# Adding up the expert rows of the next token tile ahead of the present tile's row norm, in an encoder block with experts

**Profiler page.** The page is one execution under the profiler, slowest core; times in us unless marked ns, Lnnn a source line. Parts: engine busy times, 40 slices in busy tenths (PEclk is TensorE's granted clock), DMA queues, the critical chain, the costliest instruction groups (busy, mean ns, idle before and its releaser), DMA issues.

```text
span 2254.7 us, 32659 instructions
## 1 busy us (share of the span) xinstructions
PE 2048.2 (91%) x12909; PEld 1646.9 (73%) x12909; DVE 1661.7 (74%) x1744; ACT 1192.3 (53%) x1055; POOL 188.9 (8%) x223
## 2 busy tenths in 40 slices
PE   6898899998998999877999999999999999999980
PEld 5777777777665887755888787778787788787760
DVE  3666677767666333359888989888989898998974
ACT  4333333332344222325676777777777777777751
POOL 1111111110000000001010101000101001010002
PEclk8999999998999999878999999999999999999995
DMA  4111111110112235226999999999999999999965
GB/s 116 30 39 39 39 39 39 39 30 2 48 42 71 71 94 192 101 103 242 333 380 367 370 377 364 367 359 375 365 387 361 379 370 375 376 382 371 363 245 196
DMA packets 165073, 498.04 MB, mean 221 GB/s; under 512 B 11959, under 2 KB 85815, under 8 KB 132183
## 3 DMA queue, kind: packets, MB, share of 16 engines
q1 hardware_dynamic: 153463, 454.82, 55.6%
q0 software_dynamic: 6912, 25.17, 3.0%
q10 hardware_dynamic: 4608, 16.78, 1.8%
HBM read 475.76 MB, written 20.97 MB: 220 GB/s over the span
## 4 chain that ended last, share of the span: by engine, by line
PE 37%; DVE 27%; DMA 23%; ACT 7%; issue 6%; SPq 0%; DVEq 0%; POOL 0%; POOLq 0%; ACTq 0%
PE ps L675 35%; DMA arena<-in_w_gate_up_dram 15%; DVE w L2130 15%; DMA arena<-in_w_down_dram 7%; ACT w L1547 6%; DVE xs L2337 1%; DVE xgT L2222 1%; DVE arena L2209 1%; PE ps L1078 1%; DVE arena L1830 1%; DVE cols_lo L1680 1%; DVE actT L2226 0%; DVE arena L1803 0%; DVE arena L2240 0%; DVE arena L1731 0%
## 5 line engine op out<-in xcount | busy, mean ns | idle before, releaser
L2130 DVE TENSOR_TENSOR w<-arena,w 128x2048 fp32r<-128x2048 f32 x384 | 869.8, 2285 | 136.0 <-ACT w L1547 135.1
L1547 ACT ACTIVATE w<-arena 128x2048 fp32r<-128x2048 f32 x384 | 734.3, 1917 | 338.2 <-DMA arena<-in_w_gate_up_dram 216.9
L675 PE MATMUL ps<-w,xgT 128*128 128x512 f32 x3072 | 724.7, 394 | 2.0 <-DVE w L2130 1.9
L675 PEld LDWEIGHTS ps<-w,xgT 128*128 128x128 f32 x3072 | 573.2, 189 | 142.0 <-issue 17.0
L675 PE MATMUL ps<-w,actT 128*128 128x512 f32 x1536 | 366.7, 396 | 26.3 <-DVE w L2130 11.4
L675 PEld LDWEIGHTS ps<-w,actT 128*128 128x128 f32 x1536 | 287.2, 190 | 93.7 <-DVE w L2130 20.2
L616 POOL TENSOR_TENSOR waited<-ones 128x1 f32<-128x1 f32 x65 | 49.9, 768 | 1489.2 <-PE ps L1179 1012.3
L675 PE MATMUL ps<-hT_hi,cols_lo 128*128 128x512 f32 x480 | 140.4, 393 | 0.0
L675 PE MATMUL ps<-arena 64*64 64x64 f32 (+4 forms) x1056 | 120.3, 286 | 2.0 <-DVE arena L2018 1.1
L1369 ACT ACTIVATE pw_c<-ps 128x512 f32<-128x512 f32 x40 | 23.9, 597 | 154.7 <-PE ps L675 154.7
L675 PE MATMUL ps<-hT_hi,whi 128*128 128x512 f32 x352 | 102.6, 432 | 1.9 <-ACT whi L1290 1.9
(11 more groups left out here) (290 smaller groups left out, 2347.3 us busy)
## 6 DMA issues: line engine op xcount, KB each, us to landing
arena<-in_w_gate_up_dram SPq DMA_DIRECT2D x256, 1024.0 KB, 7.1
arena<-in_w_down_dram SPq DMA_DIRECT2D x128, 1024.0 KB, 7.0
arena<-in_w_in_dram SPq DMA_DIRECT2D x60, 512.0 KB, 5.4
expert_rows<-arena ACTq DMA_DIRECT2D x32, 512.0 KB, 8.4
xs<-in_x_dram SPq DMA_DIRECT2D x8, 512.0 KB, 5.1
arena<-in_w_branch_b_dram SPq DMA_DIRECT2D x8, 512.0 KB, 6.1
arena<-in_w_out_dram SPq DMA_DIRECT2D x2, 2048.0 KB, 7.8
arena<-in_w_branch_a_dram SPq DMA_DIRECT2D x8, 256.0 KB, 5.6
```

The lines of the kernel that those rows point to most:

```text
L675: return nc.tensor.matmul(o, lhsT, rhs, start=start, stop=stop, **kw)
L1547: A(w_hl[b][0], w_raw[b], ACT.Copy).then_inc(s(f"hi_ready{b}"), 1)
L2130: V.tensor_tensor(w_hl[b][1], w_raw[b], w_hl[b][0].bitcast(F32), ALU.subtract)\
```

**Timings so far.**

- median of 3 runs: 2258.16 us (2256.45 to 2278.23)
- profiled execution's own time: 2256.55 us
- its span in the trace: 2254.7 us
- busy: TensorE (PE), VectorE (DVE), ScalarE (ACT), GpSimd (POOL): 2048.2, 1661.7, 1192.3, 188.9 us
- granted TensorE clock, share of full speed, over the span: 0.953
- first row add of the last stage starts: 2216.49 us
- last output operation starts, and its length: 2250.33 us, 1.28 us

**Computes.**

```python
def rms_norm(x, w):
    xf = x.astype(jnp.float32)
    y = xf * lax.rsqrt(jnp.mean(xf * xf, axis=-1, keepdims=True) + EPS)
    return (y * w.astype(jnp.float32)).astype(x.dtype)
...
def moe_ffn(h, router_w, router_b, w_gate_up, b_gate_up, w_down, b_down):
...
    yb = lax.map(expert_block, (xb, block_expert)).reshape(-1, D)
    contrib = (yb[dest].astype(jnp.float32) * gate_sorted[:, None]).astype(h.dtype)
    out = jnp.zeros((n_tok, D), h.dtype).at[tok_sorted].add(contrib)
    return out.reshape(Bsz, S, D)
...
def reference(...):
...
        x = x + moe_ffn(h2, router_w[layer], router_b[layer], w_gate_up[layer],
                        b_gate_up[layer], w_down[layer], b_down[layer])
    return rms_norm(x, norm_f_w)
```

**Patch.** The loop over tiles is cut into two functions, the adds and the norm. The adds of tile t+1 now stand in VectorE's program ahead of the norm steps of tile t. The programs of ScalarE, GpSimd and SyncE are the same, and so are the operations, their sizes and their buffers. The two waits ahead of a tile's adds now stand once ahead of the four.

```diff
             dve.wait_ge(s("late_params_loaded"), 32)
-            for t in range(TT):
+            def add_experts(t):
+                dve.wait_ge(s(f"yg_loaded{t}"), 16 * TOPK)
+                dve.wait_ge(s("bd_added"), 2 * t + 2)
                 for j in range(TOPK):
                     k = t * TOPK + j
-                    dve.wait_ge(s(f"yg_loaded{t}"), 16 * TOPK)
                     if j:
                         dve.wait_ge(s("y_added"), k)
-                    else:
-                        dve.wait_ge(s("bd_added"), 2 * t + 2)
                     V.scalar_tensor_tensor(out=xs[:, t, :], in0=yg[k], scalar=gate[:, t, j:j + 1], in1=xs[:, t, :],
                                            op0=ALU.mult, op1=ALU.add).then_inc(s("y_added"), 1)
+
+            def final_norm(t):
                 dve.wait_ge(s("ms_sum"), 2 * TT + t + 1)
                 eps_and_inverse(3 + t, slice(t, t + 1))
                 dve.wait_ge(s("ms_inv"), 3 + t)
@@ -2343,6 +2344,12 @@
                     dve.wait_ge(s(f"out_stored{t % 2}"), 16)
                 V.scalar_tensor_tensor(out=orow[t % 2], in0=xs[:, t, :], scalar=ms[:, 2, t:t + 1], in1=nwf,
                                        op0=ALU.mult, op1=ALU.mult).then_inc(s("out_ready"), 1)
+
+            add_experts(0)
+            for t in range(1, TT):
+                add_experts(t)
+                final_norm(t - 1)
+            final_norm(TT - 1)
```

**Predicted.** The last 38 us were taken as a strict VectorE-ScalarE series; adds 21.9, norms 3.7 and tail 3.7 make 29.3 us against 35.1, 5.8 less. From about 2255, it forecast 2252.0 us, range 2249.5 to 2255.5.

**Effect.** The kernel needs nearly the same time, 0.49% less.

| | before | after |
|---|---|---|
| median of 19 runs each | 2268.39 us (2249.90 to 2278.23) | 2255.10 us (2241.71 to 2266.22) |
| ratio, with its 95% interval | | 0.9951 [0.9928, 0.9975] |
| profiled execution's own time | 2256.55 us | 2250.01 us |
| its span in the trace | 2254.7 us | 2248.3 us |
| first row add of the last stage starts | 2216.49 us | 2216.96 us |

In this comparison the kernel is faster, by well under 1%. The ratio on the earlier 2258.16 us is 2247.1 us, 11 us less, with an interval from 5.6 to 16.3 us. The last stage itself gives 6.91 us (35.12 - 28.21) in the two traces. So two questions stand: what made the 6.91 us, and whether the other 4 us belong to the change.

The account below looks back on a forecast made before the run.

Parts of the forecast that it names:

- The series with ScalarE: Last stage: VectorE idles 4.9 us for squares and 2.2 us for roots; next tile's adds cover squares and first long root.
- The norms and the tail: Last stage: two norms between adds stay exposed, 3.7 us together; tail behind the last adds grows from 3.1 to about 3.7.
- The adds: Last stage on VectorE: four groups of a tile's four adds, 5.45 us each, 21.9 us in all; no operation taken away.
- The gathers: Fetching 2.1 MB per tile takes about 5.4 us; tile 1's rows may come up to half a microsecond late.
- The stores: End of the last stage: the last two stores now overlap and may add some tenths of a microsecond.
- The way to a slower time: Gapless VectorE holds up GpSimd's gather issue; last rows land some 12 us later, about 2261 us; slower by over 1%: 0.02.
- The time: Whole kernel: 2252.0 us, with 2249.5 to 2255.5 to hold it 8 times in 10; within 1%: 0.97.

**Why the prediction was right about the mechanism and wrong about the time.**

The prediction put the last stage at 29.3 us instead of 35.1, a gain of 5.8 us, and the time at 2252.0 us, with 2249.5 to 2255.5 around it. The stage gained 6.91 us in the traces, and the time by the measured ratio is 2247.1 us. Two steps failed: the term for the adds, which was about 1.0 us too long, and the range, which took the rest of the program to repeat within a few microseconds.

The cause of the gain in the last stage is the order. With the adds of the next tile ahead of the norm and every wait kept, the stretch from the first row add to the last output operation's end took 28.81 us instead of 35.12. With the 12 waits also taken out, as in the change, it took 28.21; with these waits taken out alone, in the order of before, 34.30. So of 6.91 us the order makes 6.31, and the waits 0.60 on top of it.

- **The series with ScalarE: right.** The prediction said that VectorE stood idle for each tile's square, about 1.2 us, and for a long first root, and that the next tile's adds would cover this. After the change VectorE has no wait for a square left (4.9 us before), and its waits for roots fell from 2.2 to 1.1 us.
- **The norms and the tail: right.** It put 3.7 us on the two norms that stay between adds, and 3.7 us on the tail behind the last adds. Measured: 1.82 us twice (2227.50 to 2229.32, and 2234.48 to 2236.30), 3.64 in all, and a tail of 3.72 us (2241.45 to 2245.17). Its own parts, about 0.6 and about 1.2 us for each norm, give 3.6.
- **The adds: sized too long.** It took four groups of 5.45 us as 21.9 in all (they add up to 21.8). Measured from the first add to the norm step behind it: 10.54 us for the first eight, 5.16 and 5.15 for the others, 20.85. This is the term that failed: about 1.0 us, and with it the gain was put at 5.8 instead of 6.91 us. Two things were not counted. The prediction said that no operation is taken away, and gave the 12 removed waits no term; but each had cost 0.07 us between two adds: one add followed the next after 1.39 us with its second wait and after 1.32 without it. And a group's length of 5.45 us ends with the last result, while the next operation that does not use that result starts sooner: 0.08 us in the later groups (5.24 long, 5.16 to the next start).
- **The gathers: right.** GpSimd's gathers fetch the expert rows, and the prediction allowed up to half a microsecond for tile 1's to come late. The chain of waits of the changed kernel shows that they landed at 2222.32 (2215.91 + 6.41) and that the add followed at 2222.34, 1.42 us after the add in front of it (2220.92). Where the rows were no limit, with the order changed and every wait kept, it was 1.20. The loss is 0.22 us, and it is as much as the two changes made alone, 6.31 by the order and 0.82 by the waits, add up to beyond 6.91.

```profile
2215.91 6.41 DMA arena<-expert_rows,pos
2222.32 0.02 issue
2222.34 1.30 DVE xs L2336
2223.64 0.02 issue
2223.66 1.30 DVE xs L2336
```

- **The stores: less than feared.** Some tenths were allowed for the last two stores of output rows, which now overlap. From the last output operation's end to the end of the span it is 3.1 us after (2245.17 to 2248.3) and 3.1 before.
- **The way to a slower time: did not come about.** VectorE without gaps was to hold up GpSimd's issue of gathers, so that the last rows land some 12 us later; no trace shows a delay of that size. The sixteenth gather was issued 10.42 us after the first add's start, against 10.79 before. One gather's issue, at 2217.16, took 1.90 us, and those behind it 1.01 to 1.11; with VectorE idle they took 0.94.
- **The time: wrong, by its range.** The range of 2249.5 to 2255.5 us went a few microseconds to either side, as if the program around the stage repeated to that. It does not. The same changed kernel gave a ratio of 0.9951 [0.9928, 0.9975] in the comparison of the result and 0.9997 [0.9963, 1.0030] in a second one, made afterwards; there the kernel before against itself gave 1.0006 [0.9979, 1.0034]. The kernel before had a median of 2268.39 us in the first comparison and 2256.03 in the second, 12 us apart with the same program. The three runs known at first, 2256.45 to 2278.23 us, already spread over 22 us, more than three times the gain, and the prediction did not use that. Of the 4.9 us between 2252.0 and the measured 2247.1, the larger gain in the stage makes under 1 us; the other 4 us do not arise in the stage. The forecast of 2252.0 lies inside the interval of the measured ratio, 2241.9 to 2252.5 us, and so does what the traces add up to.

What the traces add up to is 6.91 us, a ratio of 0.9969 on 2258.16 us. It lies in both intervals of the changed kernel, and 0.9951 is taken as this plus scatter. The second interval holds 1 as well, so that a gain in the time of the whole program is shown by the first comparison alone; the gain in the stage is shown by every trace. That the surplus of 4 us is scatter is argued and not shown outright: the first add starts between 2210.20 and 2226.34 us in three traces with the order of before, and at 2216.96, 2219.09 and 2219.78 with the new one. An effect of a few microseconds ahead of the stage could not be told from this spread and stays open; the programs of the engines have the same operations up to there.

**What to carry to other kernels.**

An engine that waits for another in a series of tiles can do the next tile's independent work in that gap: here it took 6.3 of 35.1 us from the stage by order alone. When sizing such a gap, count the waits that are already met as well (0.07 us each here), and take a group's length to the next start and not to the last result. When the gain is smaller than the spread of whole runs, read it from the start and end of the stage in the trace, and compare the kernel before with itself once to know what a ratio is worth.

**What had not been expected.**

**A wait that is already met is not free on VectorE when it is the second one of an operation.** With the wait for the gathered rows and the wait for the last sum ahead of an add, the adds start 1.39 us apart; with the second alone 1.32 us, for an add of 1.28 us. The 12 waits are 12 instructions of the program; why each costs time when it is met was not tried. The chain of waits of the kernel before, and then that of the kernel with the waits alone taken out, in the first tile:

```profile
2216.49 1.30 DVE xs L2337
2217.89 1.30 DVE xs L2337
2219.28 1.29 DVE xs L2337
```

```profile
2226.34 1.30 DVE xs L2336
2227.66 1.30 DVE xs L2336
2228.99 1.30 DVE xs L2336
```

The page "VectorE: DVE Perf Modes" of the Trainium skill, section "The DRAIN you can't avoid", reports that eight copies took the same time with a semaphore behind each as with one behind the last. No run here repeats that case; measured here is another one, a second wait in front of an operation, and it cost 0.07 us an operation.

**The spread of whole runs arises mostly ahead of the last stage, and goes with TensorE's granted clock.** Among the 35 runs of the kernel before in the second comparison, the 12 runs with a mean granted clock of 0.950 of full speed or less have a median of 2270.7 us, and the 9 with 0.954 or more one of 2250.8 us. In the trace with the latest first add (2226.34 us, clock 0.949; order of before, 12 waits taken out) the norm ahead of the experts already starts 11.69 us later than in the first trace of before (clock 0.953), although nothing differs between the two kernels up to there. VectorE's timeline, first of the kernel before, then of the one with the waits alone taken out:

```profile
935.85 2.48 DVE L2124 SCALAR_TENSOR_TENSOR arena<-xs,ms,arena 128x1024 f32<-128x1024 f32 x2
```

```profile
947.54 2.48 DVE L2124 SCALAR_TENSOR_TENSOR arena<-xs,ms,arena 128x1024 f32<-128x1024 f32 x2
```

Most of this delay arises between 76 and 512 us: the first of the 64 operations of VectorE's line 1803 starts 1.6 us later (77.3 against 75.7), the last 11.6 us later (511.5 against 499.9). Windows of the same two kernels over a part of that stretch show a lower clock (columns: window, length, busy us and instructions of the engines PE, PEld, DVE, ACT, POOL, granted clock, DMA share, GB/s):

```profile
300.00:400.00 100.00, 90.95 (x1064) 76.33 (x1065) 73.91 (x165) 37.15 (x63) 16.05 (x12) 0.97 0.16 39
```

```profile
300.00:400.00 100.00, 87.08 (x970) 71.22 (x969) 71.16 (x156) 34.55 (x57) 16.74 (x12) 0.93 0.17 43
```

From 300 to 400 us the clock was 0.93 instead of 0.97, that is, more of the time at the lower of its two levels, 1.2 GHz, and less at 2.4 GHz, and the trace has 970 matmuls there instead of 1064. Whether the lower clock makes the delay or follows from it was not tried.
